# Differential attention: q and k of a head pair as two 512-column slabs over half of the rows, with the three engines' queues rearranged

## The edit

For each pair, the q and k columns are laid side by side, and the 512 columns are cut in two slabs by rows of the weight. A projection step is then 12 matmuls of 512 columns over 4 row chunks; the two halves of the tokens go to two PSUM banks, and each bank takes both slabs before it is done. The slabs of a pair now come in the order qk, qk, v, in the first pair too. The square, sum, root and scaling of q and k now run for each half of the tokens (q and k together) instead of for q and for k. The order of the work is rewritten for TensorE, ScalarE and VectorE; in the three schedules below only the new text is shown, the old one stands in the listing above. (`row_slabs` was there before. A helper also writes to one of two columns of a small scratch tile, which is left out.)

```diff
-        DA_SLABS = [("v", 0), ("q", 0), ("k", 0)] + [(kind, p) for p in range(1, PAIRS) for kind in "qkv"]
...
-        def da_bank(s):
-            return accs[:, {"v": 0, "q": 1, "k": 3}[DA_SLABS[s][0]], :]
+        v_bank = accs[:, 0, :]
+
+        def qk_rows(t):
+            return accs[:, 1 + 2 * t, :]
...
         def da_tensor(pe):
-            def project(s, t):
+            def qk_part(p, part, t):
+                s = 3 * p + part
                 if t == 0:
-                    kind, p = DA_SLABS[s]
                     pe.wait_ge(lo_ready, n_d + s + 1)
-                    if p >= 1 and kind == "v":
-                        pe.wait_ge(S("d_v"), p)
-                    if p >= 1 and kind != "v":
-                        pe.wait_ge(S("d_normed"), qk(kind, p - 1) + 1)
-                mm = project_tokens(n_d + s, da_bank(s), blocks=(t,))
+                if p >= 1 and part == 0:
+                    pe.wait_ge(S("d_normed"), 2 * (p - 1) + t + 1)
+                if p == 0:
+                    pe.wait_ge(xh_ready, 4 * 5 + 2 * t + part + 1)
+                    pe.wait_ge(xl_ready, 4 * 5 + 2 * t + part + 1)
+                for k in range(4):
+                    mm = three(qk_rows(t), xh[:, 4 * part + k, t * P:(t + 1) * P],
+                               xl[:, 4 * part + k, t * P:(t + 1) * P],
+                               W(whi, n_d + s, k, 0, 512, 512), W(wlo, n_d + s, k, 0, 512, 512),
+                               part == 0 and k == 0, part == 1 and k == 3)
                 if t == 1:
                     mm.then_inc(slab_used, 1)
+                elif part == 1:
+                    mm.then_inc(S("qk_first"), 1)
+
+            def v_part(p, t):
+                s = 3 * p + 2
+                if t == 0:
+                    pe.wait_ge(lo_ready, n_d + s + 1)
+                    if p >= 1:
+                        pe.wait_ge(S("d_v"), p)
+                mm = project_tokens(n_d + s, v_bank, blocks=(t,))
+                if t == 1:
+                    mm.then_inc(slab_used, 1)
             def turn_qk(kind, p):
                 i = qk(kind, p)
-                pe.wait_ge(S("d_normed"), i + 1)
+                pe.wait_ge(S("d_normed"), 2 * p + 2)
                 if p >= 1 and kind == "q":
...
+            qk_part(0, 0, 0)
+            turn_part(pe, 5, 3)
+            qk_part(0, 0, 1)
+            qk_part(0, 1, 0)
+            qk_part(0, 1, 1)
+            v_part(0, 0)
             turn_qk("q", 0)
+            turn_qk("k", 0)
+            v_part(0, 1)
+            scores(0)
             for p in range(1, PAIRS):
+                u = 2 * (p - 1)
+                qk_part(p, 0, 0)
+                scores(u + 1)
+                qk_part(p, 0, 1)
+                if p >= 2:
                     turn_o(p - 2)
+                qk_part(p, 1, 0)
                 turn_prob(u)
+                qk_part(p, 1, 1)
                 values(u)
                 turn_prob(u + 1)
+                v_part(p, 0)
+                turn_qk("q", p)
+                turn_qk("k", p)
+                v_part(p, 1)
                 values(u + 1)
+                if p < PAIRS - 1:
+                    scores(u + 2)
...
-            def square(kind, p):
-                s, i = da_at(kind, p), qk(kind, p)
-                act.wait_ge(slab_used, n_d + s + 1)
-                if i >= 2:
-                    act.wait_ge(S("d_sums"), i - 1)
-                nc.scalar.activation(sq_tok[:, i % 2, :], da_bank(s), ACT.Square).then_inc(S("d_sq"), 1)
-
-            def root(kind, p):
-                i = qk(kind, p)
-                act.wait_ge(S("d_sums"), i + 1)
+            def square(p, t):
+                if t == 0:
+                    act.wait_ge(S("qk_first"), p + 1)
+                else:
+                    act.wait_ge(slab_used, n_d + 3 * p + 2)
+                if p >= 1:
+                    act.wait_ge(S("d_sums"), 2 * p + t - 1)
+                nc.scalar.activation(sq_tok[:, t, :], qk_rows(t), ACT.Square).then_inc(S("d_sq"), 1)
+
+            def root(p, t):
+                act.wait_ge(S("d_sums"), 2 * p + t + 1)
                 act.wait_ge(S("scale_ready"), SCALES.index("eps") + 1)
-                for t in range(TB):
-                    ins = nc.scalar.activation(std8[:, i % 2, 4 * t:4 * t + 4], ssum8[:, i % 2, 4 * t:4 * t + 4],
-                                               ACT.Sqrt, bias=eps_raw[:, t:t + 1], scale=1.0 / HD)
-                ins.then_inc(S("d_std"), 1)
+                nc.scalar.activation(std8[:, t, :], ssum8[:, t, :], ACT.Sqrt, bias=eps_raw[:, t:t + 1],
+                                     scale=1.0 / HD).then_inc(S("d_std"), 1)
...
             high(2)
             raw_root_scalar(act, 6)
             high(3)
+            square(0, 0)
+            square(0, 1)
+            root(0, 0)
+            root(0, 1)
             high(4)
             take("q", 0)
             take("k", 0)
+
+            for p in range(1, PAIRS):
                 u, s = 2 * (p - 1), 3 * p
+                if p >= 2:
+                    o_square(p - 2)
                 v_copy(p - 1)
+                if p >= 2:
+                    o_root(p - 2)
+                bring_table(ACT.Exp)
+                if p == 1:
+                    lambda_scalar(act)
+                exps(u)
                 high(s + 2)
+                if p >= 2:
+                    o_high(p - 2)
                 exps(u + 1)
                 bring_table(ACT.Sqrt)
                 prob_copy(u)
+                square(p, 0)
+                high(s + 3)
+                square(p, 1)
+                root(p, 0)
+                root(p, 1)
                 high(s + 4)
+                take("q", p)
+                take("k", p)
                 prob_copy(u + 1)
+
+            o_square(2)
             v_copy(3)
...
-            def sums(kind, p):
-                i = qk(kind, p)
-                dve.wait_ge(S("d_sq"), i + 1)
-                nc.vector.tensor_reduce(ssum8[:, i % 2, :], sq_tok[:, i % 2, :].rearrange("p (g n) -> p g n", n=HD),
+            def sums(p, t):
+                dve.wait_ge(S("d_sq"), 2 * p + t + 1)
+                nc.vector.tensor_reduce(ssum8[:, t, :], sq_tok[:, t, :].rearrange("p (g n) -> p g n", n=HD),
                                         AX_X, ALU.add).then_inc(S("d_sums"), 1)
-            def normed(kind, p):
-                s, i = da_at(kind, p), qk(kind, p)
-                dve.wait_ge(S("d_std"), i + 1)
-                nc.vector.reciprocal(rstd8[:, i % 2, :], std8[:, i % 2, :]).then_inc(S("d_rstd"), 1)
-                dve.wait_ge(S("d_rstd"), i + 1)
-                if i >= 2:
-                    dve.wait_ge(S("d_qk_turned"), i - 1)
-                nc.vector.tensor_tensor(qk_tok[:, i % 2, :].rearrange("p (g n) -> p g n", n=HD),
-                                        da_bank(s).rearrange("p (g n) -> p g n", n=HD),
-                                        rstd8[:, i % 2, :].unsqueeze(2).broadcast_to([P, 8, HD]),
-                                        ALU.mult).then_inc(S("d_normed"), 1)
+            def normed(p, t):
+                dve.wait_ge(S("d_std"), 2 * p + t + 1)
+                nc.vector.reciprocal(rstd8[:, t, :], std8[:, t, :]).then_inc(S("d_rstd"), 1)
+                dve.wait_ge(S("d_rstd"), 2 * p + t + 1)
+                if p >= 1:
+                    dve.wait_ge(S("d_qk_turned"), 2 * p)
+                dst = qk_tok[:, :, t * T:(t + 1) * T].rearrange("p r (g n) -> p r g n", n=HD)
+                unit = qk_rows(t).rearrange("p (r g n) -> p r g n", r=2, n=HD)
+                by = rstd8[:, t, :].rearrange("p (r g) -> p r g", r=2).unsqueeze(3).broadcast_to([P, 2, 4, HD])
+                nc.vector.tensor_tensor(dst, unit, by, ALU.mult).then_inc(S("d_normed"), 1)
...
             low(3)
+            sums(0, 0)
+            sums(0, 1)
+            normed(0, 0)
+            normed(0, 1)
             low(4)
+
+            for p in range(1, PAIRS):
                 u, s = 2 * (p - 1), 3 * p
+                if p >= 2:
+                    o_mean(p - 2)
                 biased(u)
+                if p >= 2:
+                    o_normed(p - 2)
+                biased(u + 1)
+                if p == 1:
+                    lambda_vector(dve)
+                combined(u)
+                if p >= 2:
+                    o_low(p - 2)
                 low(s + 2)
+                combined(u + 1)
+                sums(p, 0)
+                sums(p, 1)
+                normed(p, 0)
+                normed(p, 1)
                 low(s + 3)
                 low(s + 4)
...
-    parts = [in_slabs(i["da_w_in_2"][0][:, k * D:(k + 1) * D]) for k in range(3)]
-    slabs += [parts[k][0] for k in (2, 0, 1)]
-    slabs += [parts[k][pair] for pair in range(1, 4) for k in range(3)]
+    w = i["da_w_in_2"][0]
+    for pair in range(4):
+        q, k, v = (w[:, at + pair * IN_W:at + (pair + 1) * IN_W] for at in (0, D, 2 * D))
+        slabs += [*row_slabs(np.concatenate([q, k], axis=1)), in_slabs(v)[0]]
```

(105 more changed lines are left out.)

## The program it belongs to

```python
q, k, v = jnp.split(xn @ w_in, 3, axis=-1)
q = _rms(q.reshape(B, T, H, 2, Dh), q_gain) * (Dh ** -0.5)
k = _rms(k.reshape(B, T, H, 2, Dh), k_gain)
...
s = jnp.einsum('bhmqd,bhmkd->bhmqk', qb, k)
p = jax.nn.softmax(s + bias[None, :, None], axis=-1)
a = p[:, :, 0] - lmbda * p[:, :, 1]
o = jnp.einsum('bhqk,bhkd->bhqd', a.astype(v.dtype), v)
...
o = _rms(o, subln) * (1.0 - lam_init)
return o.reshape(B, T, H * 2 * Dh) @ w_out
```

## Where the time went without the edit

| | before |
|---|---|
| median time | 1636.17 us |
| the profiled execution's own time | 1635.93 us |
| its span | 1633.8 us |
| TensorE matmul busy | 1620.3 us (99%) |
| TensorE weight load busy | 1377.5 us (84%) |
| VectorE busy | 1048.1 us (64%) |
| ScalarE busy | 851.5 us (52%) |
| chain that ended last | TensorE 91%, VectorE 5%, ScalarE 2%, issue 1% |
| cast of a slab on ScalarE (line 239) | 265 times, mean 1909 ns |
| low part of a slab on VectorE (line 243) | 265 times, mean 2302 ns |

### One profiled run, no edit

One profiled execution on the slowest core, in us unless ns is written; L12 is line 12 of the kernel. 1 busy time (PEld: TensorE's weight loads), 2 busy tenths in 40 slices (PEclk: granted clock), 3 DMA queues, 4 the chain that ended last, 5 costly groups with the idle time before them and its releaser, 6 DMA issues.

```text
span 1633.8 us, 23441 instructions
## 1 busy us (share of the span) xinstructions
PE 1620.3 (99%) x9158; PEld 1377.5 (84%) x9158; DVE 1048.1 (64%) x1192; ACT 851.5 (52%) x1074; POOL 49.9 (3%) x49
## 2 busy tenths in 40 slices
PE   8999999999999999999999999999999999999999
PEld 7878888867888888888988888888888888888887
DVE  6766566777655676667777666676667444466665
ACT  5655444665444465445775544554445455554443
POOL 1100000000000030000100000000000000000000
PEclk9999999999999999999999999999999999999999
DMA  9535554314545454544344554454545444435540
GB/s 370 198 130 196 203 194 177 144 68 178 204 183 205 180 193 181 205 180 171 142 165 168 206 206 180 181 195 180 204 180 201 173 156 179 168 144 204 206 180 26
DMA packets 42714, 294.19 MB, mean 180 GB/s; under 512 B 4736, under 2 KB 5040, under 8 KB 8592
## 3 DMA queue, kind: packets, MB, share of 16 engines
q1 hardware_dynamic: 39168, 281.04, 45.7%
q0 software_dynamic: 2752, 10.58, 1.8%
q10 hardware_dynamic: 720, 1.51, 0.2%
HBM read 289.96 MB, written 3.15 MB: 179 GB/s over the span
## 4 chain that ended last, share of the span: by engine, by line
PE 91%; DVE 5%; ACT 2%; issue 1%; DMA 0%; POOL 0%; ACTq 0%; DVEq 0%; POOLq 0%
PE ups L270 26%; PE accs L249 14%; PE accs L251 14%; PE accs L250 14%; PE ups L268 11%; DVE wlo L243 2%; PE ups L273 2%; ACT whi L239 1%; DVE h L678 1%; PE ups L454 1%; PE ups L408 1%; PE ups L405 1%; PE ups L410 1%; PE ups L2317 1%; PE ups L1353 1%
## 5 line engine op out<-in xcount | busy, mean ns | idle before, releaser
L243 DVE TENSOR_TENSOR wlo<-raw,whi 128x2048 fp32r<-128x2048 f32 x265 | 609.3, 2302 | 225.7 <-ACT whi L239 225.7
L270 PE MATMUL ups<-xhl,whi 128*128 128x512 f32 x1824 | 634.2, 396 | 0.0
L239 ACT CAST whi<-raw 128x2048 fp32r<-128x2048 f32 x265 | 505.2, 1909 | 104.9 <-PE accs L251 104.9
L268 PE MATMUL ups<-xhl,wlo 128*128 128x256 f32 x1596 | 445.1, 279 | 0.0
L270 PEld LDWEIGHTS ups<-xhl,whi 128*128 128x128 f32 x1824 | 331.0, 188 | 64.1
L268 PEld LDWEIGHTS ups<-xhl,wlo 128*128 128x128 f32 x1596 | 300.9, 189 | 10.1
L249 PE MATMUL accs<-whi,hidh 128*128 128x512 f32 x692 | 271.7, 393 | 0.0
L251 PE MATMUL accs<-whi,hidl 128*128 128x512 f32 x692 | 269.5, 389 | 0.0
L250 PE MATMUL accs<-wlo,hidh 128*128 128x512 f32 x692 | 269.3, 389 | 0.0
L249 PE MATMUL accs<-whi,xhl 128*128 128x256 f32 (+1 forms) x464 | 159.4, 343 | 0.3 <-DVE xhl L2143 0.3
L251 PE MATMUL accs<-whi,xhl 128*128 128x256 f32 (+1 forms) x464 | 153.6, 331 | 0.0
(11 more groups left out here) (264 smaller groups left out, 1585.9 us busy)
## 6 DMA issues: line engine op xcount, KB each, us to landing
raw<-weights SPq DMA_DIRECT2D x265, 1024.0 KB, 4.8
gain<-gains POOLq DMA_DIRECT2D x9, 512.0 KB, 4.0
rel_scratch<-sub_rstd POOLq DMA_DIRECT2D x1, 2048.0 KB, 16.7
big<-rel_scratch POOLq DMA_DIRECT2D x1, 1536.0 KB, 8.9
h<-x_in SPq DMA_DIRECT2D x2, 512.0 KB, 5.5
raw<-weights SPq DMA_DIRECT2D x2, 512.0 KB, 8.0
tabs<-consts POOLq DMA_DIRECT2D x1, 1024.0 KB, 7.3
gain<-gains ACTq DMA_DIRECT2D x1, 512.0 KB, 6.7
```

Of the source, the lines that this page charges most:

```text
L239: nc.scalar.copy(whi[:, m % SPLIT, :], raw[:, m % RAW, :]).then_inc(hi_ready, 1)
L243: nc.vector.tensor_tensor(wlo[:, m % SPLIT, :], raw[:, m % RAW, :], whi[:, m % SPLIT, :].bitcast(F32), ALU.subtract).then_inc(lo_ready, 1)
L268: nc.tensor.matmul(bank[:, 0:T], W(wlo, n, k, j * P, (j + 1) * P), xh[:, k, :], start=False, stop=False)
L270: mm = nc.tensor.matmul(bank, W(whi, n, k, j * P, (j + 1) * P), xhl[:, :, k, :], start=k == 0, stop=k == KC - 1)
```

## Measured

New time over old: 0.9987, so close to no change.

The kernel takes 1633.76 us after the change (median of 22 runs, 1633.17 to 1634.86), against 1635.99 us before (22 runs). The ratio is 0.9987, with a 95% interval of 0.9981 to 0.9993: faster by 2.2 us, or 0.13%. The profiled execution after took 1633.67 us, with a span of 1631.6 us.

What follows compares the result with a forecast made beforehand. The prediction took TensorE to bound the kernel where the change acts. It summed 2.1 us saved and about 1.1 us given back to some 1 us net, forecasting 1635.0 us, between 1632.8 and 1638.3.

Steps and rivals of the forecast that it cites:

- TensorE bounds the stage, so the gain is TensorE work removed: First attention projection (758.6 us) to output projection (845.6 us): TensorE almost gapless; only removed TensorE work gains, 2.1 us.
- Two narrow matmuls cost 0.240 us and one wide one 0.229 us, so 192 of them give 2.1 us: q and k projections: per pair 96 matmuls of 256 columns become 48 of 512; 192 times 0.011 saves 2.1 us.
- About 1.1 us is given back, since the transposes of q and k now wait for a chain of square, sum, root and scaling: q and k transposes, behind half of v (2.9 us): waits of 0.8 us in first pair, 0.1 to 0.3 in later ones.
- TensorE is busy almost without a gap before, so the new queues can only create waits: Attention stage: laying out ScalarE's and VectorE's queues anew removes no TensorE work and can only create waits.
- Some 1 us net: Sum over the attention stage: 2.1 us saved, about 1.1 given back, some 1 us net.
- the likeliest of the three outcomes: Whole kernel time within 0.2% of before, chance 0.76; faster by over 0.2% had 0.11, slower by over 0.2% 0.13.
- The strongest way to the other side, a late second square in every pair and 1.5 us of waiting four times: ScalarE, every pair: cast, two exponentials and two table loads delay the second square; TensorE waits, for about 1640 us.

Runs made afterwards that it cites:

- the wide and the narrow kernel: Against the change: wide, both squares ahead of the weight cast, 1633.32 us; narrow, each 512-column q and k matmul issued as two of 256, 1635.71 us.

## Afterwards

### Why the prediction was right, and where it missed

The main cause is the width of the q and k matmuls. Issuing each 512-column matmul as two of 256, with everything else as after the change, takes 1635.71 us against 1633.76 us: 1.95 us of the 2.2 us.

- **TensorE bounds the stage, so the gain is TensorE work removed.** Right as to the bound. The stretch from the first projection of the attention to its output projection went from 86.95 to 84.64 us, and that holds the whole of the difference of the spans (1633.8 to 1631.6 us). Work removed is 1.9 us of it; the rest is waits, as told below.
- **Two narrow matmuls cost 0.240 us and one wide one 0.229 us, so 192 of them give 2.1 us.** Right, and near in size. The stretch gives 1.91 us when the wide and the narrow kernel compared both wait in no later pair, which is 1.91 / 192 = 0.010 us each. The times give 1.95 us between the change as it is and its narrow form; between the kernel with both squares ahead of the weight cast (1633.32 us) and the narrow form they give 2.4 us. The Trainium skill, in "TensorE: Matmul & The Clock Gate", section "Back-to-back issue gap", puts the spacing of isolated matmuls at full clock at the columns over 2.4 GHz plus 2.5 ns, and says that in a stream of weight loads and matmuls both set the spacing. An estimate from the first figure would be 192 times 2.5 ns, or 0.5 us. This kernel is such a stream, each matmul with its own weight load, and the trace shows four times that estimate; the measurement decides.
- **About 1.1 us is given back, since the transposes of q and k now wait for a chain of square, sum, root and scaling.** This step failed in size. The term was 0.8 us for the first pair and 0.1 to 0.3 us for each of the three later ones, and the sum took the lower end. The chain is about as long as was said: with the transposes put ahead of v TensorE waits 3.08, 2.08, 2.74 and 2.74 us. But the half of v that stands before them covers it nearly exactly. What is left is 0.6 us. In the first pair the transposes start 0.37 us late, of which the profile shows 0.21 us as idle, and with the 0.06 us that transposes behind a wait take longer this costs 0.43 us, where 0.8 us was forecast. The second pair waits for nothing, and each of the last two loses 0.09 us. Moving the weight cast out of the chain confirms the last: the distance between the last two pairs went from 22.30 to 22.20 us.
- **TensorE is busy almost without a gap before, so the new queues can only create waits.** This step failed too, and by more: 1.0 us of waits that went was put at nothing. The kernel before had four short waits of its own, ahead of the k transposes of the first pair (0.31 us late), the transposes of the first probabilities (0.21 us), and the q transposes of the last two pairs, which stood right behind those of the probabilities (0.14 and 0.15 us); with 0.06 us each for the slower transposes behind them that is some 1.0 us. The new order with the same narrow matmuls has one wait of 0.4 us in their place, and its stretch is 86.39 us, 0.56 us shorter. The last of the four shows in the distance between the last two pairs: 22.83 us before, 22.64 us in the new order with narrow matmuls. That is 0.19 us in a window whose busy time is 23.00 of 23.00 us. The Trainium skill, in "Perfetto Trace Analysis", section "Tensor Engine Instruction (MATMUL, LD_WEIGHTS)", says that the profiler estimates the end of such an instruction; the trace agrees, with matmuls of 0.28 us that start 0.12 us apart. So the three transposes ahead of those of q in the last pair are recorded up to 840.71 + 0.49 = 841.20 us, past the start of q's at 841.19 us, and no idle time is seen.
- **Some 1 us net.** Too small by 1.2 us, because the waits that went were left out and those that came were put too high: 1.9 us of work removed, less 0.6 us of new waits, plus 1.0 us of old ones makes 2.3 us, and the stretch is 2.31 us shorter. The range and the likeliest of the three outcomes held, with the net more than doubled by terms that the sum had wrong. That the new order removed the old waits is read from the starts in the traces; no run has wide matmuls in the old order, and by the times the order alone gives 0.2 us, where the interval includes zero.
- **The strongest way to the other side, a late second square in every pair and 1.5 us of waiting four times.** Did not happen. The cast does delay the second square (without it the scaling of the last pair came 0.84 us earlier), but only some 0.1 us of that reached TensorE in each of the last two pairs.

### What to carry to other kernels

On an engine that is busy throughout, count instructions and measure their pace from start to start. At the same total of columns, half as many matmuls saved 0.010 us for each that went, and that was most of what this large rewrite gave. A longer chain on other engines costs only what sticks out beyond the work placed in front of its consumer; take that from the ends and starts of the two, and look for such a wait in the kernel before as well, where a busy share of 100% can hide it.

### What the runs showed of the hardware

Waits of TensorE cost more than their length. With the transposes ahead of v, a wait of 3.08 us and two of 2.74 us were each followed by a granted clock of 0.50 to 0.57 of full speed, mostly the 1.2 GHz level, in a stretch of 2 us that began 0.6 to 1.1 us after the wait; after the wait of 2.08 us the clock stayed at 1.00, the 2.4 GHz level. The lower clock cost some 4.5 us beside 10.64 us of waits. The Trainium skill, in "TensorE: Matmul & The Clock Gate", section "What's actually happening", says that the clock is gated by how busy the engine has been, and this trace agrees.

A short wait has a tail of its own: four transposes right behind one are recorded with 0.66 us, without one with 0.60 us.
